# Order of the three weight loads of an item wider than 128 rows

## The chip, the cores and the metric

The kernel runs on one core of one Trainium2 chip. The metric is the device time of one execution in microseconds (us), lower is better. Before the change the runs took 2010.52 us in the median of three (2009.96 to 2015.63).

## What is computed

One decoder layer over 1024 tokens of 1024 float32 values: a token mixer (a state-space branch and a windowed attention branch), a layer norm, a mixture of experts, a layer norm. The change touches the mixture of experts alone. There, each token picks 8 of 64 experts, and each expert e does for its tokens

```
def swiglu(x, w_gate, w_up, w_down):
    return (jax.nn.silu(x @ w_gate) * (x @ w_up)) @ w_down

    def expert_block(acc, blk):
        e, rows, g = blk
        yb = swiglu(x2[rows], w_gate[e], w_up[e], w_down[e])
        return acc.at[rows].add(yb * g[:, None].astype(x2.dtype)), None
```

`w_gate[e]` and `w_up[e]` are 1024x256, `w_down[e]` is 256x1024: three matrices of 1 MB each in float32.

## The kernel before

The last part of the kernel, the function `experts` (from line 2586), works through 64 **items**. An item is one expert with all of its tokens, 96 to 192 rows, padded to one of the eight widths in `WIDTHS` (192, 160, 152, 144, 136, 128, 112, 96). The items are sorted by width, widest first; each width has a loop of its own on every engine, whose body handles two items, since every buffer exists twice (index j). Items wider than 128 rows are called wide here, the others narrow. The rows of a wide item past the 128th are its rest; they take a path of their own, in quarters of rows.

For item n, with buffer j = n mod 2:

- **SyncE** (SP) sends the weights two items ahead, in `load` (line 2658). It reads the number of the expert and issues three DMAs, one for each matrix, each after a wait that says that the buffer is free. The buffer of gate is free when the gate matmuls of item n - 2 are done, that of up when its up matmuls are done (`gu_done`). The buffer of down is read twice: by the split into a high and a low part (`lo_made`), and, for a wide item, by the matmuls of the rest, which read it unsplit (`rest_done`).
- **TensorE** (PE) does in `turn` (line 2755) for item n: gate and up matmuls (line 2770), the transposes of the rows of item n + 1 (2739, 2747), the matmuls of the rest (2786, counted by `rest_done`), the down matmuls in three passes (`mm3`, lines 92 to 94), and at the start of the next turn the small sums that give the row numbers (1934, 1937).
- **ScalarE** (ACT) applies silu (2841), then makes the high part of the down weights of item n + 1 (`split_hi`, 2821), copies half of its transposed rows (2826), and scales the results (2853 for the rest, 2859 for the main rows).
- **VectorE** (DVE) keeps the row numbers for the scatter (2907), which waits until the scatter of item n - 2 has landed, computes later row numbers and selections (1924 and others), makes the hidden values (2914 to 2918) and then the low part of the down weights of item n + 1 (2889).
- **GpSimd** (POOL) gathers the token rows of later items (1908, and 1912 for the rest) and scatters the results with an addition in DRAM (2706 for the rest, 2712 for the main rows). Scatters of two items may name the same token row, so each scatter waits until the one before it has landed.

The three loads of a wide item stand in the order gate, up, down; those of a narrow item in the order down, gate, up. SP's loads use one DMA queue (q1), the gathers and scatters of POOL another (q0); both run on the same 16 DMA engines.

Of the kernel before, what the change touches and what calls it, by code (L numbers as in the profile page):

```python
# [23 lines left out]
P = 128  # L24
# [2561 lines left out]
def experts(nc, m, cst, io, scr, it, ln2, merged, out, routing):  # L2586
# [6 lines left out]
    with ExitStack() as stack:  # L2593
        a = Memory(nc, stack, m)
        QD = D // 4
        GATE, UP, DOWN = range(3)
# [45 lines left out]
        def classes(eng):  # L2642

            return by_class([read_end(eng, n) for n in range(len(WIDTHS))])
# [8 lines left out]
        with nc.Block() as block:  # L2653
            @block.sync
            def _(sp):
                routing_sync(sp)

                def load(n, j, width):
                    e = sp.value_load(it.item_e[0:1, bass.ds(n, 1)], min_val=0, max_val=NE - 1)
                    free = [sp.snap(v) for v in (4 * (n - 2) + 2, 4 * (n - 2) + 4, 2 * (n - 2) + 2)]  # L2660
                    rest_free = sp.snap(n - 1)
                    for w in (GATE, UP, DOWN) if width > P else (DOWN, GATE, UP):
                        if w < DOWN:
                            sp.wait_ge(gu_done, free[w])
                        if w == DOWN:
                            if width > P:
                                sp.wait_ge(rest_done, rest_free)
                            sp.wait_ge(lo_made, free[w])
                        sp.dma_start(raw[j][w].unsqueeze(1), src[w][:, bass.ds(e, 1), :]).then_inc(ld[j][w], 16)

                kinds, rest_pairs, pairs = classes(sp)
                for width, first, end in kinds:
                    with sp.Fori(first, end) as i:
                        for j in range(2):
                            load(2 * (i + 1) + j, j, width)
                for name, row in (("gain", io["ln2_g"]), ("shift", io["ln2_b"])):
                    sp.dma_start(ln2[name][:, :], row.broadcast_to((P, D))).then_inc(ln2["loaded"], 16)
                for j in range(2):
                    sp.wait_ge(scattered[j], 16 * (pairs + 1))
                norm.load(sp)  # L2680
                norm.store(sp)
# [420 lines left out]
```

## Time and profile before

| | us |
|---|---|
| runs, median of three | 2010.52 |
| profiled execution, its own time | 2011.27 |
| profiled execution, span from the first to the last instruction | 2009.5 |
| PE busy | 1934.8 (96% of the span) |
| DVE busy | 1108.5 |
| ACT busy | 771.4 |
| POOL busy | 546.3 |

The stage of the experts takes the last 845 us or so of the span. The 40 slices of the page show PE at 9 tenths or more and DMA at 8 to 9 tenths in all of it except the last slice, and a granted clock of TensorE of 9 tenths or more up to there. Busy PE does not say that nothing waits: matmuls overlap in the records, so a small delay shows as a longer distance between the starts of two items rather than as idle time.

### The profile page before, as it was taken

To read this page: it belongs to the slowest core of one execution; us is meant where nothing else is said; L and a number is where in the kernel's file an instruction comes from. 1 tells how busy PE (TensorE), PEld (TensorE's weight loads), DVE (VectorE), ACT (ScalarE), POOL (GpSimd) and SP (SyncE) were. 2 spreads that over 40 slices of the span, in tenths; PEclk is the share of its full clock that TensorE was granted. 3 is DMA by queue.
4 is the path that set the end of the run, shared out by engine and by line. 5 is a ranking of instruction groups with operands and counts; after the bars stand their busy time and mean duration, and the time that the engine had idled before them with its cause. 6 is when DMAs were issued, how large, how long until landed. Compare 5 with 4: busy or idle time off the path is not lost.

```text
span 2009.5 us, 38558 instructions
## 1 busy us (share of the span) xinstructions
PE 1934.8 (96%) x12659; PEld 1677.5 (83%) x12659; DVE 1108.5 (55%) x3370; ACT 771.4 (38%) x1527; POOL 546.3 (27%) x894
## 2 busy tenths in 40 slices
PE   8999999999999999999999999999999999999991
PEld 8878889888988778888787788988988889998981
DVE  6645563565466543232657755555555556666654
ACT  3624542554244531111544033334333444343334
POOL 7465665000022300000100233433444442222210
PEclk9999999999999999999999999999999999999996
DMA  4522212212333521110431489999999999999995
GB/s 165 120 79 64 75 48 74 64 48 64 90 104 109 143 63 47 47 47 16 141 128 63 175 295 309 313 329 315 313 324 331 333 326 367 368 374 340 344 339 191
DMA packets 173655, 376.11 MB, mean 187 GB/s; under 512 B 24852, under 2 KB 115892, under 8 KB 148720
## 3 DMA queue, kind: packets, MB, share of 16 engines
q1 hardware_dynamic: 147568, 307.58, 42.5%
q0 software_dynamic: 25408, 67.16, 14.8%
q8 instruction: 58, 0.95, 0.2%
q14 instruction: 45, 0.37, 0.1%
q10 hardware_dynamic: 576, 0.05, 0.0%
HBM read 322.05 MB, written 63.14 MB: 192 GB/s over the span
## 4 chain that ended last, share of the span: by engine, by line
PE 36%; DMA 11%; DVE 2%; ACT 2%; issue 1%; DVEq 0%; POOLq 0%; POOL 0%; SPq 0%; ACTq 0%
PE ps_gu L2770 18%; DMA scr_acc<-y_main,out_idx 8%; PE ps_ye L92 2%; PE ps_ye L94 2%; PE ps_ye L93 2%; PE ps_gu L2739 2%; PE ps_wo L92 2%; PE ps_ye L2786 2%; PE ps_wo L94 2%; PE ps_wo L93 2%; DMA w_raw<-in_exp_w_up 1%; DMA wo_raw<-in_w_out 1%; DMA x_main<-scr_x,idx 1%; PE ps_xt L2747 0%; PE ps_xt L1934 0%
## 5 line engine op out<-in xcount | busy, mean ns | idle before, releaser
L2770 PE MATMUL ps_gu<-xe,w_raw 128*128 128x136 f32 (+7 forms) x4096 | 504.1, 284 | 1.6 <-DMA w_raw<-in_exp_w_up 1.6
L2770 PEld LDWEIGHTS ps_gu<-xe,w_raw 128*128 128x128 f32 x4096 | 492.5, 191 | 2.2 <-DMA w_raw<-in_exp_w_up 1.9
L2712 POOL DMA_INDIRECT scr_acc<-y_main,out_idx x64 | 99.6, 1556 | 277.8 <-DMA scr_acc<-y_main,out_idx 147.6
L1192 ACT ACTIVATE w_raw_first<-w_raw_first,o_stage 128x128 f32<-128x128 f32 (+1 forms) x192 | 86.4, 450 | 199.2 <-DVE o_stage L1138 198.4
L2889 DVE TENSOR_TENSOR w_lo<-w_raw,w_hi 128x1024 fp32r<-128x1024 f32 x128 | 150.4, 1216 | 2.2 <-ACT w_hi L2821 2.2
L2821 ACT ACTIVATE w_hi<-w_raw 128x1024 fp32r<-128x1024 f32 x128 | 128.0, 1048 | 35.7 <-DMA w_raw<-in_exp_w_down 35.3
L2859 ACT ACTIVATE y_main<-ps_ye,gate 128x512 f32<-128x512 f32 (+2 forms) x128 | 88.1, 688 | 115.8 <-PE ps_ye L94 115.8
L2706 POOL DMA_INDIRECT scr_acc<-y_rest,out_idx x38 | 66.7, 1756 | 216.5 <-ACT y_rest L2853 203.0
L2841 ACT ACTIVATE e_silu<-ps_gu 128x128 f32<-128x128 f32 (+7 forms) x128 | 36.1, 282 | 208.5 <-PE ps_gu L2770 177.6
L2914 DVE TENSOR_TENSOR e_h<-e_silu,ps_gu 128x128 f32<-128x128 f32 (+7 forms) x128 | 37.2, 290 | 138.3 <-PE ps_gu L2770 135.7
L92 PE MATMUL ps_ye<-w_hi,e_h_hi 128*128 128x512 f32 (+2 forms) x256 | 107.0, 418 | 0.4 <-DVE e_h_lo L2918 0.2
L1924 DVE TENSOR_SCALAR e_sel<-e_slots,e_place 128x256 bf16<-128x256 bf16 (+1 forms) x520 | 105.5, 282 | 0.0
L94 PE MATMUL ps_ye<-w_hi,e_h_lo 128*128 128x512 f32 (+2 forms) x256 | 100.3, 392 | 0.0
L93 PE MATMUL ps_ye<-w_lo,e_h_hi 128*128 128x512 f32 (+2 forms) x256 | 100.0, 391 | 0.0
L1350 POOL TENSOR_TENSOR o_stage<-o_stage,att_wts 128x512 f32<-128x512 f32 x8 | 8.8, 1098 | 295.0 <-DVE att_wts L1340 295.0
L1908 POOL DMA_INDIRECT x_main<-scr_x,idx x64 | 68.6, 1071 | 74.4 <-issue 48.8
L1089 PE MATMUL ps_mixer<-merged,w_raw_first 128*128 128x64 f32 x560 | 85.4, 260 | 1.1 <-DVE w_raw_first L1146 1.1
L1089 PEld LDWEIGHTS ps_mixer<-merged,w_raw_first 128*128 128x128 f32 x560 | 77.7, 191 | 10.4 <-ACT w_raw_first L1201 1.8
L1151 DVE COPY o_stage<-ps_mixer 128x64 f32<-128x64 f32 x192 | 42.5, 221 | 75.6 <-PE ps_mixer L1089 75.2
L92 PE MATMUL ps_mixer<-v_w_hi,xT_hi 128*128 128x512 f32 x192 | 79.6, 415 | 2.5 <-DVE merged L916 2.3
L907 DVE TENSOR_TENSOR v_w_lo<-v_w_raw,v_w_hi 128x512 fp32r<-128x512 f32 x48 | 33.4, 697 | 83.3 <-ACT v_w_hi L903 83.3
L92 PE MATMUL ps_mixer<-xT_hi,w_hi_first 128*128 128x512 f32 x192 | 78.3, 408 | 0.7 <-ACT states L607 0.7
(518 smaller groups left out, 4686.4 us busy)
## 6 DMA issues: line engine op xcount, KB each, us to landing
w_raw<-in_exp_w_gate SPq DMA_DIRECT2D x64, 1024.0 KB
w_raw<-in_exp_w_up SPq DMA_DIRECT2D x64, 1024.0 KB
w_raw<-in_exp_w_down SPq DMA_DIRECT2D x64, 1024.0 KB
w_raw_first<-in_w_in SPq DMA_DIRECT2D x24, 512.0 KB
v_w_raw<-in_w_in SPq DMA_DIRECT2D x48, 256.0 KB
scr_att<-o_stage SPq DMA_DIRECT2D x16, 264.0 KB, 2.9
att_prev<-scr_att SPq DMA_DIRECT2D x16, 264.0 KB, 4.2
merged<-in_x_cols SPq DMA_DIRECT2D x8, 512.0 KB, 8.5
```

The costliest lines, as they stand in the source:

```text
L92: eng.matmul(out, lh, rh, start=first, stop=False, skip_group_check=True)
L93: eng.matmul(out, lh, rl, start=False, stop=False, skip_group_check=True)
L94: return eng.matmul(out, ll, rh, start=False, stop=last, skip_group_check=True)
L1089: ins = pe.matmul(ps_o[:, w % 2, 0:DH], probs_T[:, w % 2, P * j:P * j + P], v_cur[:, kb, P * hp + DH * h2:P * hp + DH * h2 + DH], start=(j ...
L1192: act.activation(probs[:, w % 2, 0:n], probs[:, w % 2, 0:n], ACT.Exp, scale=-1.0, bias=o_stage[:, blk, at + 1:at + 2], accum_out=o_stage[: ...
L1908: pool.indirect_dma_start(out=self.x_main[j][0:rows, :], out_offset=None, in_=self.x_rows[0], in_offset=bass.IndirectOffsetOnAxis(ap=self. ...
L1924: ins = dve.tensor_scalar(self.sel[:, s, 0:slots], self.slots[:, 0:slots], self.place[:, s:s + 1], None, ALU.is_equal)
L2712: pool.indirect_dma_start(out=acc_rows[0], out_offset=bass.IndirectOffsetOnAxis(ap=out_idx[j][0:rows, 0:1], axis=0), in_=y_main[j][0:rows, ...
L2770: ins = pe.matmul(ps_gu[:, 2 * w + c, 0:width], w3(raw[j][w])[:, k, P * c:P * c + P], xT[:, k, 0:width], start=(k == 0), stop=(k == KD - 1))
L2821: act.activation(piece_of(hi[j], piece), piece_of(raw[j][DOWN], piece), ACT.Copy).then_inc(hi_made, 1)
L2859: act.activation(y_main[j][0:rows, 512 * half:512 * half + 512], ps_y[0:rows, half, :], ACT.Copy, scale=gate[j][0:rows, 0:1]).then_inc(y_e ...
L2889: tt(piece_of(lo[j], piece), piece_of(raw[j][DOWN], piece), piece_of(hi[j], piece).bitcast(F32), ALU.subtract).then_inc(lo_made, 1)
```

## The change

For a wide item, too, the loads are issued in the order down, gate, up. Each load keeps the waits that it had.

```
                     rest_free = sp.snap(n - 1)
-                    for w in (GATE, UP, DOWN) if width > P else (DOWN, GATE, UP):
+                    for w in (DOWN, GATE, UP):
                         if w < DOWN:
                             sp.wait_ge(gu_done, free[w])
                         if w == DOWN:
```

(The lines after these are as before: for a wide item down waits for `rest_done`, then for `lo_made`, and each load is one `dma_start` behind its waits.)

## Rows read from the trace of the kernel before

**Rows 1.** Windows: length, busy times of the engines (instructions), PE clock, DMA share, GB/s
```profile
1475.00:1650.00 175.00, 175.00 (x1595) 155.55 (x1594) 100.42 (x384) 69.87 (x121) 74.94 (x56) 1.00 0.98 322
1655.00:1810.00 155.00, 154.64 (x1284) 144.10 (x1283) 97.49 (x389) 61.20 (x97) 37.85 (x29) 1.00 1.02 371
```

**Rows 2.** Chain of waits: start, length, what; gate and up matmuls of wide items
```profile
1394.37 7.95 PE ps_gu L2770 x64
1407.74 7.95 PE ps_gu L2770 x64
...
1629.88 7.52 PE ps_gu L2770 x64
1642.83 7.52 PE ps_gu L2770 x64
```

**Rows 3.** Groups by line and form: gate and up matmuls, 64 an item
```profile
L2770 PE MATMUL ps_gu<-xe,w_raw 128*128 128x136 f32 x896 | 107.2, 280 | 0.0
L2770 PE MATMUL ps_gu<-xe,w_raw 128*128 128x144 f32 x640 | 80.9, 287 | 0.0
```

**Rows 4.** Timeline of SP, the last wide items: start, length, queue, line, transfer
```profile
1646.81 0.33 SPq L2669 DMA_DIRECT2D w_raw<-in_exp_w_gate  x1
1650.38 0.33 SPq L2669 DMA_DIRECT2D w_raw<-in_exp_w_up  x1
1652.62 2.10 SPq L2669 DMA_DIRECT2D w_raw<-in_exp_w_down  x2
```

**Rows 5.** Timeline of ACT: the split that waited for that down load
```profile
1661.52 2.01 ACT L2821 ACTIVATE w_hi<-w_raw 128x1024 fp32r<-128x1024 f32 x2 [1.97 <-DMA w_raw<-in_exp_w_down]
```

**Rows 6.** Windows of 1 us before that down load is issued
```profile
1649.00:1650.00 1.00, 1.00 (x11) 1.00 (x10) 0.51 (x2) 1.00 (x2) 0.00 (x0) 1.00 1.04 213
1650.00:1651.00 1.00, 1.00 (x11) 1.00 (x11) 0.55 (x3) 0.72 (x2) 0.00 (x0) 1.00 1.02 377
1651.00:1652.00 1.00, 1.00 (x16) 0.54 (x18) 1.00 (x3) 0.64 (x2) 0.00 (x0) 1.00 1.02 410
1652.00:1653.00 1.00, 1.00 (x11) 0.57 (x4) 1.00 (x2) 0.43 (x1) 0.00 (x0) 1.00 0.97 389
```

**Rows 7.** Timeline of POOL: two main scatters and the rest scatter between them
```profile
1644.03 1.58 POOL L2712 DMA_INDIRECT scr_acc<-y_main,out_idx  x1 [1.26 <-ACT y_main L2859]
...
1653.91 1.79 POOL L2706 DMA_INDIRECT scr_acc<-y_rest,out_idx  x1 [5.60 <-ACT y_rest L2853]
1656.97 1.58 POOL L2712 DMA_INDIRECT scr_acc<-y_main,out_idx  x1 [1.27 <-ACT y_main L2859]
```

**Rows 8.** Line 2712 from 1200 to 1650 us (wide items): issue to landing
```profile
DMA to landing us min/median/max: 6.2/6.5/7.8
```

**Rows 9.** Line 2712 from 1655 to 1950 us (narrow items): issue to landing
```profile
DMA to landing us min/median/max: 9.2/10.1/11.5
```

**Rows 10.** Chain of waits, narrow items: scatters of which each releases the next
```profile
1680.65 10.87 DMA scr_acc<-y_main,out_idx
1692.61 10.15 DMA scr_acc<-y_main,out_idx
```

**Rows 11.** Timeline of DVE in a wide item: from the kept row numbers to the hidden values
```profile
1641.20 0.16 DVE L2907 COPY out_idx<-idx 128x3 int32<-128x3 int32 x1
...
1642.86 0.16 DVE L1947 TENSOR_TENSOR e_idx_f<-ps_xt,e_neg_slot 128x3 f32<-128x3 f32 x1 [1.44 <-PE ps_xt L1937]
...
1648.66 0.30 DVE L2914 TENSOR_TENSOR e_h<-e_silu,ps_gu 128x136 f32<-128x136 f32 x1 [2.06 <-PE ps_gu L2770]
```

**Rows 12.** Timeline of PE: gate and up matmuls of narrow items, the first and the last
```profile
1655.42 7.39 PE L2770 MATMUL ps_gu<-xe,w_raw 128*128 128x128 f32 x64
1666.50 7.39 PE L2770 MATMUL ps_gu<-xe,w_raw 128*128 128x128 f32 x64
...
1951.03 3.81 PE L2770 MATMUL ps_gu<-xe,w_raw 128*128 128x96 f32 x32 [0.45 <-DMA w_raw<-in_exp_w_up]
...
1958.11 7.28 PE L2770 MATMUL ps_gu<-xe,w_raw 128*128 128x96 f32 x64
```

**Rows 13.** Chain of waits: the load that ended the wait at 1951.03
```profile
1931.31 19.68 DMA w_raw<-in_exp_w_up
```

More of the change, by code:

```diff
@@ L2661, in load @@
                     rest_free = sp.snap(n - 1)
-                    for w in (GATE, UP, DOWN) if width > P else (DOWN, GATE, UP):
+                    for w in (DOWN, GATE, UP):
                         if w < DOWN:
```

## The prediction

> **What bounds the kernel now.** I read the windows first, then the chain of waits, then the timelines of SP, POOL and DVE in one wide item. The windows over the wide items show PE busy for all of 175.00 us [rows 1], and the chain of waits goes from one item's matmuls to the next item's on PE alone: an item of width 144 takes 1407.74 - 1394.37 = 13.37 us, one of width 136 takes 1642.83 - 1629.88 = 12.95 us [rows 2]. So where the change acts, PE sets the time. But the DMA engines stand close behind it: their share is 0.98 at 322 GB/s with wide items, 1.02 at 371 GB/s with narrow ones [rows 1]. In the narrow items the chain runs through scatters of which each waits for the one before [rows 10], and near the end PE waits 0.45 us for an up load that took 19.68 us to land [rows 12, 13]. A wide item has some DMA time to spare, a narrow one has none.
>
> **What moves.** No instruction is added or taken out: 3 loads for each of 36 wide items, as before. What moves is when they are issued. Call T the issue of down, 1652.62 in the rows; before, gate was issued at 1646.81, T - 5.8, and up at 1650.38, T - 2.2 [rows 4] (the row at T holds two issues; the second is the down of the first narrow load turn). Down waits for the matmuls of the rest, which PE does behind gate and up. Moving it to the front of SP's queue can't make that wait end sooner, so down is issued at T as before, and gate and up, whose buffers have long been free, now stand behind it. With 0.33 us an issue [rows 4] and a little for the waits, they go at about T + 0.4 and T + 0.8: gate 6.2 us later, up 3.0 us later. Nothing but the loads of the next items is behind them on SP. Down gets the queue to itself.
>
> *Does a late gate or up stop PE?* T is 1652.62 - 1642.83 = 9.8 us into its item. The item two places on starts its gate matmuls 2 x 12.95 - 9.8 = 16.1 us after T among wide items [rows 2], and at the passage to narrow ones at 1666.50, 13.9 us after T [rows 12]; up is needed half a matmul block (3.7 us) later. The three loads are 3.15 MB, and all that the DMA engines carry in a 136 item is 322 GB/s x 12.95 us = 4.17 MB. At the 371 GB/s of the narrow items [rows 1] that is 11.2 us; add 0.8 for the issues, and the last load is in by about T + 12, gate by about T + 9. Both are in time, by some 5 us at the passage. Cost on PE in the wide items: 0. Without that cover it would be the lateness itself, once an item.
>
> *Does an earlier down help?* Down landed 8.9 us after T, and ACT waited 1.97 us for it [rows 5]. ACT has slack there: PE shows no idle time in these items. The gain is 0 to begin with; nothing on the path waits for the down weights.
>
> *What is handed to the narrow items.* This is the term I cost above zero. Between 1649 and 1653 the DMA engines moved 0.213 + 0.377 + 0.410 + 0.389 = 1.39 MB [rows 6]. Most of it was gate and up of the item two on; this is now sent after T, so the narrow items begin with more weights outstanding. At most it is all of the 1.39 MB, and at least what stands over the 213 GB/s of the first window, 1.39 - 0.85 = 0.54 MB. At 371 GB/s that is 1.5 to 3.7 us of DMA time. If the DMA engines never rest in the narrow items, the lag is carried through to the last up load, where PE has no slack at all [rows 12, 13], and the time grows by as much. If they have gaps there, it fades to 0. The share of 1.02 [rows 1] speaks for the first, so I keep most of it: +2.5 us, with ends 0 and +3.7.
>
> Sum: 0 (wide items) + 0 (down earlier) + 2.5 (lag at the end) = +2.5 us. The profiled execution took 2011.27 us (span 2009.5 and 1.8 around it), so it becomes 2013.8; against the median of the runs, 0.75 lower, it is **2013.0 us**. Anything within 0.3% of 2010.52, that is 6.0 us, I call no change, since a measurement of this kernel can hardly tell it.
>
> **Rival 1: the scatters become the bound (slower).** In wide items a main scatter lands 6.5 us after its issue [rows 8], in narrow ones 10.1, at most 11.5 [rows 9]. One reason may be that the scatter of a wide item, issued 1656.97 - 1652.62 = 4.35 us after T [rows 4, 7], now finds down alone in the load queue, most of it moved; with the change it finds up to 3 MB there, as in the narrow items. POOL's cycle is then: landing L, 1.09 us until the next issue (1680.65 + 10.87 = 1691.52, then 1692.61 [rows 10]), 1.79 us for the rest scatter [rows 7], then the main scatter: L + 2.9. Until L = 12.95 - 2.9 = 10.05 nothing comes later than now. Past that POOL falls behind in each item of width 136, of which there are 896/64 = 14, and past 10.5 in those of width 144 too, of which there are 640/64 = 10 [rows 3]. It takes 1.44 + 2.06 + some 0.8 = 4.3 us of lag until DVE, which keeps the row numbers behind the landing of the scatter two items back, makes the hidden values late for PE [rows 11]. At L = 10.1 the lag is 14 x 0.05 = 0.7 us: no cost. At 10.87 it is 14 x 0.82 + 10 x 0.40 = 15.5, less 4.3: +11 us. At 11.5 it is 14 x 1.45 + 10 x 1.03 = 30.6, less 4.3: +26 us. Against it: the rest of the cycle, from about T + 12 on, has no weights in it, and the median of the narrow items is just at the edge. The mechanism decides from L = 10.4 on (14 x 0.35 = 4.9).
>
> The Trainium skill has a rule that makes this rival stronger: in "DMA: Bandwidth & Descriptors", section "Queues, rings and completion order", it says that each DMA engine takes turns between the queues that have work, a packet from each. By it, a scatter is slowed by loads being present, not by how many are queued, so wide scatters would take the 10.1 us of the narrow ones, and the sum stays where it is; with the 11.5 us it would be 26 us longer. The rows agree in direction (6.5 against 10.1), but no row here separates presence from number.
>
> **Rival 2: it fades.** The extra backlog is worked off in gaps of the narrow items: +0, 2010.5 us. For it: from one 1 us window to the next the rate goes between 213 and 410 GB/s with the share near 1 [rows 6], so a share of 1 doesn't prove a full queue, and 4 us of backlog has 300 us to vanish. Against it: 19.68 us from issue to landing near the end is a long queue [rows 13].
>
> **Rival 3: faster.** Loads in a block overlap the slow scatters better, the DMA engines win time, and the narrow items lose their stalls. The stalls there are bounded: from 1655.42 to 1958.11 are 302.7 us for 27 item distances [rows 12]. Undisturbed distances are 11.08 us (1666.50 - 1655.42 [rows 12]) for the 14 items of width 128 and at most that for the 13 after them, so at least 302.7 - 27 x 11.08 = 3.5 us are stalls, and perhaps 5 if the narrower items are quicker by a tenth of a us. Taking away 5 gives 2005.5 us, still within 0.3%. There is no larger gain to be had, since PE does all of its work in any order.
>
> **How the numbers follow.** Forecast (lag carried to the end, 0 to +4 us): 0.50. It fades: 0.22. Rival 1 at a visible cost (+6 us or more): 0.20. Faster through fewer stalls: 0.08. Slower by over 0.3% is rival 1 and a small part of the forecast, where the lag is larger than its bounds: 0.22. Faster by over 0.3% needs more than the stalls hold: 0.03. The rest, 0.75, is no change. The range goes from 2008.0, inside rival 3, to 2022.0, which takes in rival 1 up to an L of 10.9.
>
> **What would show it right or wrong.** SP's timeline has the three loads of a wide item within 1 us of each other, down at the same place in the item as before. The chain of waits in wide items is PE alone, at 13.37 and 12.95 us an item. ACT's waits for down in wide items are gone. The main scatters of wide items take 8 to 10 us to land. In the narrow items the loads of the last items land 1.5 to 3.7 us later against their issue, and PE's waits for up grow from 0.45 us. It is wrong if the distance of wide items grows or DVE waits there for a scatter (rival 1), or if the waits near the end are as before (rival 2) or gone (rival 3).

## The result

The kernel after took 2015.18 us in the median of twelve runs (2010.53 to 2018.67), the kernel before 2010.59 beside it. The ratio is 1.0019 (95%: 1.0012 to 1.0027), that is +3.8 us (2.4 to 5.4), while the two medians lie 4.6 us apart; below, the ratio counts. It is slower, as forecast, by 3.8 us where the sum said 2.5, 2015.18 us where it said 2013.0, and within the 0.3% that I call no change. The profiled execution took 2015.08 us, with a span of 2013.4 us.

Windows of the kernel after over wide and over narrow items (columns as in [rows 1]). PE is still full in the first, and the DMA engines carry a little more there:

```profile
1475.00:1650.00 175.00, 175.00 (x1595) 155.55 (x1594) 103.73 (x383) 69.67 (x122) 74.12 (x56) 1.00 1.00 329
1655.00:1810.00 155.00, 154.24 (x1272) 142.37 (x1271) 95.46 (x385) 60.70 (x96) 38.72 (x29) 1.00 1.02 372
```

Timeline of SP, the loads that answer to [rows 4]. The three loads go within 1.1 us, down first, and down is nearly at the same place, 10.0 us into its item (1652.88 - 1642.87) where it was 9.8; the fourth is the first narrow turn's:

```profile
1652.88 0.33 SPq L2669 DMA_DIRECT2D w_raw<-in_exp_w_down  x1
1653.40 0.33 SPq L2669 DMA_DIRECT2D w_raw<-in_exp_w_gate  x1
1653.91 0.33 SPq L2669 DMA_DIRECT2D w_raw<-in_exp_w_up  x1
1655.43 0.33 SPq L2669 DMA_DIRECT2D w_raw<-in_exp_w_down  x1
```

Timeline of PE, gate and up matmuls of wide items. The distances are 13.37 and 12.94 us, as in [rows 2]:

```profile
1394.41 8.09 PE L2770 MATMUL ps_gu<-xe,w_raw 128*128 128x144 f32 x64
1407.78 2.45 PE L2770 MATMUL ps_gu<-xe,w_raw 128*128 128x144 f32 x18
...
1629.93 7.66 PE L2770 MATMUL ps_gu<-xe,w_raw 128*128 128x136 f32 x64
1642.87 2.33 PE L2770 MATMUL ps_gu<-xe,w_raw 128*128 128x136 f32 x18
```

Issue to landing of the main scatter, from 1200 to 1650 us and then from 1655 to 1950, as in [rows 8] and [rows 9]. The wide items' median went from 6.5 to 10.1 us, the narrow items' own value:

```profile
DMA to landing us min/median/max: 8.8/10.1/11.6
...
DMA to landing us min/median/max: 9.7/10.1/12.3
```

Chain of waits in items of width 136. It ran through PE alone before [rows 2] and now runs from scatter to scatter, yet at PE's pace (12.46 and 12.82 us apart):

```profile
1567.76 9.40 DMA scr_acc<-y_main,out_idx
1580.22 9.84 DMA scr_acc<-y_main,out_idx
1593.04 10.78 DMA scr_acc<-y_main,out_idx
```

VectorE now waits for scatters in the wide items. This is its line of waits from 1200 to 1655 us (total, times, longest); in the kernel before it has no such wait there:

```profile
DVE out_idx L2907 <- DMA scr_acc<-y_main,out_idx: 24.3, 29, 1.5
```

PE keeps its distances all the same. So the wide items cost nothing, and all of the loss comes after them. At the **passage**, where the narrow items begin, the last wide scatter takes 12.27 us, where the one of the kernel before took 11.52, and it is issued later too. The chain of waits of after, and behind it the line of before:

```profile
1657.63 12.27 DMA scr_acc<-y_main,out_idx
...
1670.98 10.66 DMA scr_acc<-y_main,out_idx
```
```profile
1656.97 11.52 DMA scr_acc<-y_main,out_idx
```

The timeline of DVE shows who waits for it: DVE stands idle for 3.14 us until it can keep the row numbers (line 2907), and the hidden values of that item (line 2914) come behind that in its order of work. Before, the same two waits were 1.92 and 2.18 us.

```profile
1670.01 0.17 DVE L2907 COPY out_idx<-idx 128x3 int32<-128x3 int32 x1 [3.14 <-DMA scr_acc<-y_main,out_idx]
1673.84 0.28 DVE L2914 TENSOR_TENSOR e_h<-e_silu,ps_gu 128x128 f32<-128x128 f32 x1
...
1681.86 0.17 DVE L2907 COPY out_idx<-idx 128x3 int32<-128x3 int32 x1 [3.50 <-DMA scr_acc<-y_main,out_idx]
```

And the transposes of PE, one block an item, of after and then of before: two distances of 11.61 and 11.54 us where the kernel before has 11.08 and 11.07. That is 1.0 us. Of it, 0.35 us lie between the start of the matmuls of line 2770 and the transpose at 1685.52, where PE waits for gathered rows (7.58 us against 7.23); the rest lies behind the transposes, where PE's next matmuls need the hidden values.

```profile
1662.84 1.04 PE L2739 MATMUL ps_gu<-ident,x_main 128*128 128x128 f32 x8
...
1673.91 1.04 PE L2739 MATMUL ps_gu<-ident,x_main 128*128 128x128 f32 x8
...
1685.52 1.07 PE L2739 MATMUL ps_gu<-ident,x_main 128*128 128x128 f32 x8 [0.19 <-DMA x_main<-scr_x,idx]
...
1697.06 1.04 PE L2739 MATMUL ps_gu<-ident,x_main 128*128 128x128 f32 x8
```
```profile
1673.72 1.04 PE L2739 MATMUL ps_gu<-ident,x_main 128*128 128x128 f32 x8
...
1684.80 1.04 PE L2739 MATMUL ps_gu<-ident,x_main 128*128 128x128 f32 x8
...
1695.87 1.04 PE L2739 MATMUL ps_gu<-ident,x_main 128*128 128x128 f32 x8
```

Up to 0.8 us more is lost in between and given back by 1898 us. The other 2.4 us are lost near the end. PE's timeline has five waits for weights from 1907 us on, of which three are shown; before, there were two, the one of 1.14 us that stands last here and the 0.45 of [rows 12]:

```profile
1907.52 3.83 PE L2770 MATMUL ps_gu<-xe,w_raw 128*128 128x112 f32 x32 [0.51 <-DMA w_raw<-in_exp_w_up]
...
1919.70 3.83 PE L2770 MATMUL ps_gu<-xe,w_raw 128*128 128x112 f32 x32 [0.91 <-DMA w_raw<-in_exp_w_up]
...
1950.71 7.76 PE L2770 MATMUL ps_gu<-xe,w_raw 128*128 128x96 f32 x64 [0.83 <-DMA w_raw<-in_exp_w_gate]
```
```profile
1939.80 3.81 PE L2770 MATMUL ps_gu<-xe,w_raw 128*128 128x96 f32 x32 [1.14 <-DMA w_raw<-in_exp_w_up]
```

The profile lists PE's weight loads (PEld) by themselves, and there the same waits are longer. From 1850 to 1990 us they are 3.0 + 1.3 = 4.3 us in after (first two lines: total, times, longest) and 1.9 in before (third), a difference of 2.4 us:

```profile
PEld ps_gu L2770 <- DMA w_raw<-in_exp_w_up: 3.0, 5, 1.1
PEld ps_gu L2770 <- DMA w_raw<-in_exp_w_gate: 1.3, 1, 1.3
```
```profile
PEld ps_gu L2770 <- DMA w_raw<-in_exp_w_up: 1.9, 2, 1.3
```

The chain of waits there goes through three up loads; the last answers to [rows 13] and took no longer from its issue (19.59 against 19.68 us):

```profile
1888.68 18.79 DMA w_raw<-in_exp_w_up
...
1911.37 19.78 DMA w_raw<-in_exp_w_up
...
1935.03 19.59 DMA w_raw<-in_exp_w_up
```

What was handed over can be counted. The bytes of the load queue from 1172 us to the start of the first narrow item (1655.59 us here, 1655.40 before), first of after, then of before:

```profile
q1 hardware_dynamic: 15314, 111.48, 62.9%
```
```profile
q1 hardware_dynamic: 15486, 112.81, 57.1%
```

The kernel after has moved 1.33 MB less, near the top of the forecast's 0.54 to 1.39 MB. (Counted the other way, from the start of the first narrow item to the end of the span, it has 94.03 MB to go and the kernel before 92.62, which is 1.41.)

These bytes do not stay outstanding. Counted from a transpose to the end of the span, the load queue of after has 1.45 MB more to go than that of before at the transpose that before starts at 1674 us, 0.60 at 1696, 0.43 at 1752 and 0.57 at 1898. In the same stretch PE has become 1.0 to 1.9 us later, and a gate or up load is issued only when PE has freed its buffer. So a part of the backlog has turned into lateness of PE at the passage, and some 0.6 MB of it, not 1.4, meets the last items.

### The profile page after: what moved, and what is told of

It is laid out like the page before. It is cut to its first block, busy times and chain, and to the rows that moved or that the text cites. A ratio compares the mean times of both kernels' runs of the same rounds, so it can differ in the third digit from the quotient of the medians.

```text
span 2013.4 us, 38558 instructions
## 1 busy us (share of the span) xinstructions
PE 1933.4 (96%) x12659; PEld 1675.4 (83%) x12659; DVE 1114.8 (55%) x3370; ACT 768.9 (38%) x1527; POOL 541.6 (27%) x894
## 4 chain that ended last, share of the span: by engine, by line
PE 30%; DMA 15%; DVE 2%; issue 2%; ACT 1%; POOLq 0%; POOL 0%; DVEq 0%; SPq 0%; ACTq 0%
PE ps_gu L2770 14%; DMA scr_acc<-y_main,out_idx 11%; DMA w_raw<-in_exp_w_up 3%; PE ps_wo L92 2%; PE ps_wo L93 2%; PE ps_wo L94 2%; PE ps_ye L92 2%; PE ps_ye L94 2%; PE ps_ye L93 2%; PE ps_ye L2786 2%; PE ps_gu L2739 1%; DMA x_main<-scr_x,idx 1%; ACT x_main L2991 0%; ACT x_main L2983 0%; PE ps_xt L2747 0%
## 5 line engine op out<-in xcount | busy, mean ns | idle before, releaser
L2706 POOL DMA_INDIRECT scr_acc<-y_rest,out_idx x38 | 61.6, 1621 | 251.9 <-issue 143.8
L2826 ACT ACTIVATE xe<-ps_gu 128x512 f32<-128x512 f32 (+2 forms) x63 | 36.7, 582 | 112.4 <-PE ps_gu L2739 112.4
## 6 DMA issues: line engine op xcount, KB each, us to landing
w_raw<-in_exp_w_up SPq DMA_DIRECT2D x64, 1024.0 KB, 12.2
```

## The experiments

Times come from the ratio to the kernel before, times 2010.6 us, with the 95% interval. For each kernel I also set the starts of PE's transposes against those of before, less the offset that the profile has at the start of the stage. The table is worked out from the timelines, in us of delay against before; each column is the transpose that before starts at that time:

```
                          1637   1696   1808   1898   1955 us   all runs
after                      0.0    1.0    1.8    1.0    3.4      +3.8
e1_old136                  6.9   12.2   14.2   13.0   14.5     +11.7
e2_new136                  0.0    1.4    2.0    1.3    3.5      +4.4
e3_late_same_order        22.7   25.3   24.8   24.4   26.5     +30
e4_gate_down_up            0.0    0.0    0.5    0.0    1.9      +2.6
e5_half_before             0.0    0.0   -1.3   -3.3   -5.5      -5.0
e6_half_after              0.0    3.0    2.5    0.5   -1.6      -1.8
e7_later                   0.0    5.8    5.3    4.3    6.1      +6.2
e10_pad_passage            0.0    0.9    0.8    0.7    1.4      +1.8
e11_pad_w112               0.0    0.0   -1.3   -0.2    1.7      +1.2
e12_pad2_passage           0.0    4.4    4.1    4.0    5.3      +4.8
e13_pad_w136 (see there)   8.0   12.2   12.7   12.8   14.4      -1.0
```

The passage from wide to narrow lies between the first two columns. Each row comes from one profiled execution. Up to 1775 us `e5_half_before` and `e11_pad_w112` load just what the kernel before loads: at 1696 us they agree with it to 0.1 us, at 1775 us they are 1.2 us ahead of it. So the second column is firm for one program, and in the later ones a difference of some 1.3 us can be that of two executions. (Where an expectation numbers items, it counts transposes in the timeline: the passage is at 33, the waits near the end at 54 to 58.)

### Which wide items hand the lag over

`e1_old136` has the new order in items wider than 136 and the old one in those of 136; `e2_new136` has it the other way round.

```
-                    for w in (DOWN, GATE, UP):
+                    for w in (GATE, UP, DOWN) if width == 136 else (DOWN, GATE, UP):    # e1
+                    for w in (GATE, UP, DOWN) if width > 136 else (DOWN, GATE, UP):     # e2
```

> Items of width 136 (the last 14 wide ones) keep gate, up, down; the 22 wider ones go down, gate, up. Theory (the loss is what the last wide items hand to the narrow ones): time as before, 2010.6 us, ratio 1.000 within 0.001; main scatters take 10.1 us to land only before 1470 us, and the lag of POOL is gone by 1655 us. Rival (each wide item costs a little, or the scatters' lag adds up over all wide items): 22 of 36 items changed, so some 60% of the 3.8 us, 2012.9 us.

> The other way round: only the 14 items of width 136 go down, gate, up; the 22 wider ones keep gate, up, down. Theory (the passage decides): the whole loss, +3.8 us, 2014.4 us, ratio 1.0019. Rival (all wide items share in it): 40% of it, +1.5 us, 2012.1 us.

`e2_new136` took +4.4 us (2.6 to 6.2): the last 14 wide items make the whole loss. `e1_old136` was to cost nothing, and took +11.7 us (8.8 to 14.3). That expectation was plainly wrong. The scatters of its items of width 136 (from 1505 to 1650 us), under the order of before:

```profile
DMA to landing us min/median/max: 7.7/10.9/12.2
```

In the kernel before it is 6.2/6.7/7.1 in the same window. Only what came ahead differs. My reading is that the items of 144, in the new order, left POOL behind, and that it didn't catch up. From the chain, each of these scatters released the next:

```profile
1531.24 12.18 DMA scr_acc<-y_main,out_idx
...
1546.40 10.93 DMA scr_acc<-y_main,out_idx
...
1560.31 11.61 DMA scr_acc<-y_main,out_idx
```

The distance of the first two is 15.2 us, above the 12.94 of an item, and PE lost 6.9 us in these items and 5.3 at the passage. This is rival 1 of the prediction, L above 10.4, though in a kernel that mixes the orders, and its price is about right: with L = 10.9 in the 14 items of 136 it gives 14 x 0.85 - 4.3 = 7.6 us, where PE lost 6.9. What keeps the scatters slow was not tested by itself; the places fit this: in the kernel before a scatter goes 4.36 us behind a down load and 2.78 us ahead of the next gate load (1510.27, 1514.63 and 1517.41 us), while in `e1_old136` those that took 12.18 and 10.93 us went 0.24 and 2.46 us behind a gate load (1531.00 and 1543.94 us), so that one which comes late falls among later loads. `e13_pad_w136` below shows the same state once more.

### Late loads, and down's place among them

`e3_late_same_order` keeps gate, up, down, but all three wait for `rest_done` first, so that they go as late as in the kernel after.

```
+                    if width > P:
+                        sp.wait_ge(rest_done, rest_free)
                     for w in (GATE, UP, DOWN) if width > P else (DOWN, GATE, UP):
```

> The order gate, up, down as before, but all three wait first for the matmuls of the rest, so that gate and up are issued as late as with the change while down stands last. Theory (late gate and up cost, not the order): as with the change, +3.8 us, 2014.4 us, scatters of wide items 10 us to landing. Rival (down ahead in the queue costs, since gate and up land behind it): as before, 2010.6 us. ACT waits for down in wide items again, 1 to 4 us each, at no cost.

It took +30 us (27 to 33), and the expectation failed by its reason too. ACT's timeline in a wide item: the split waits 6.48 us for down, which now lands last, and the copy of the next item's rows stands behind it.

```profile
1398.59 2.01 ACT L2823 ACTIVATE w_hi<-w_raw 128x1024 fp32r<-128x1024 f32 x2 [6.48 <-DMA w_raw<-in_exp_w_down]
1400.50 0.58 ACT L2828 ACTIVATE xe<-ps_gu 128x512 f32<-128x512 f32 x1
```

PE's small sums follow that copy, at 1401.57 in this item with a wait on ACT:

```profile
1401.57 0.35 PE L1934 MATMUL ps_xt<-e_info,e_sel 128*128 128x6 bf16 x8 [0.84 <-ACT xe L2832]
```

From 1200 to 1655 us ACT waited 153.6 us for down, against 17.2 us in the kernel before and 1.0 us in the kernel after, and the table has 22.7 us of the loss in the wide items. So the order matters: once gate and up go late, down must be first. In the change the late loads and the new order come together, and the order is what keeps the wide items free.

`e4_gate_down_up` sends gate where it was, and only up behind down:

```
-                    for w in (DOWN, GATE, UP):
+                    for w in (GATE, DOWN, UP) if width > P else (DOWN, GATE, UP):
```

> Wide items go gate, down, up: gate is issued early as before, up 2.7 us later than before. Theory (what counts is the weights not yet moved when the narrow items begin): 377 + 410 + 389 GB/s of the last 3 us were mostly gate already, so only a part of the backlog is added: +1 us, 2011.6 us, at most +2. The wide scatters land in 7 to 9 us. Rival (any load behind the rest costs all of it): +3.8 us, 2014.4 us.

It took +2.6 us (0.8 to 4.4), above the expected +1; the interval holds that and the rival's +3.8 alike. Its scatters take 8.9 us from 1200 to 1650 (6.7 to 12.4), nothing is lost at the passage, and 1.9 us near the end. So the two losses are separate: this kernel has the one without the other. It begins the narrow items with only 0.42 MB more to load than the kernel before, by the same count to the end of the span that gives 1.41 for after, but it still has 0.44 at 1898 us, where after has 0.57. What is outstanding there goes some way with the loss behind it: 0.80, 0.57, 0.57 and 0.44 MB with 2.2, 2.4, 1.8 and 1.9 us (`e2_new136`, after, `e7_later` and this one), 0.26 and 0.18 MB with 0.7 and 1.3 us (`e10_pad_passage` and `e12_pad2_passage`). But the profile of `e13_pad_w136` loses 1.6 us with nothing outstanding.

### Less weight in the narrow items

In `e5_half_before` (orders of before) and `e6_half_after` (orders of after) an item narrower than 128 loads only the first half of its down weights and computes with what the buffer holds in the other half, so these two leave out 0.52 MB an item.

```
+                        if w == DOWN and width < P:
+                            sp.dma_start(raw[j][w][:, 0:1024].unsqueeze(1), src[w][:, bass.ds(e, 1), 0:1024]).then_inc(ld[j][w], 16)
+                        else:
                             sp.dma_start(raw[j][w].unsqueeze(1), src[w][:, bass.ds(e, 1), :]).then_inc(ld[j][w], 16)
```

> The kernel before, but in the items narrower than 128 rows only the first half of the down weights is loaded (the output isn't the reference's there): a sixth less weight traffic for the last 14 items or so, 512 KB an item, 1.4 us of DMA time each, against a queue that grew by 0.3 to 0.6 us an item. Theory (the stalls near the end come from loads that land late): the two waits for up near the end (1.14 and 0.45 us) and those of ACT for down are gone, 2009 us against 2010.6. Rival (something else delays PE there): no change.

> The same halved down loads in the items narrower than 128, with all wide items in the order down, gate, up. Of the 3.6 us lost, 1.2 stood at the item 20 places before the end and 2.4 came in the last six. Theory (two parts: 1.0 to 2.0 us from late scatters at the passage to narrow items, the rest from late loads near the end): without the second part it is 1 to 1.5 us over the kernel before with halved loads, 2010.5 us. Rival (one cause, the whole loss is handed through): 3.5 us over it, 2012.5 us. Rival (nothing stays): the same as it, 2009.

They took -5.0 us (-6.8 to -3.0) and -1.8 us (-3.6 to 0); their medians are 3.9 us apart. PE waits for no up or gate load in either. The expectation of +1 to +1.5 for the difference was wrong. By the runs alone the rival fits, a whole loss that stays (3.5). Only the two profiles speak against it: the table puts 3.0 of the 3.8 us before 1696 us, ahead of any halved load, so that it is not a lag handed through to the end. In this profile the passage costs more than in that of after:

```profile
1674.93 1.09 PE L2742 MATMUL ps_gu<-ident,x_main 128*128 128x128 f32 x8 [1.39 <-DMA x_main<-scr_x,idx]
...
1686.91 1.06 PE L2742 MATMUL ps_gu<-ident,x_main 128*128 128x128 f32 x8 [0.34 <-DMA x_main<-scr_x,idx]
```

Up to there both kernels with the new order are the same program in all that is loaded. So with the new order the passage costs 1 to 3 us from one kernel or execution to the next (1.0 in after, 1.4 in `e2_new136`, 3.0 here), and I can't give its size closer. What these two do show: the waits near the end are a matter of bytes, and go away with them; the passage is another matter, and stays.

### Later still

`e7_later` holds the three loads of item n back until the down matmuls of item n - 2 are done too, 3 us more.

```
+                    if width > P:
+                        sp.wait_ge(rest_done, rest_free)
+                        sp.wait_ge(y_done, free[DOWN])
                     for w in (DOWN, GATE, UP):
```

> Wide items in the order down, gate, up, and all three loads wait until the down matmuls of the same buffer's last item are done as well, 3 us later than with the change (T + 3). Theory (each us of lateness at the passage is handed on): another 3 us times 0.37 MB is 1.1 MB more backlog, and the loss grows from 3.8 to 6 or 7 us, 2017 us, all of it in the narrow items; gate still lands some 4 us before PE wants it. Rival (the loss is a step that comes as soon as loads stand behind the rest): 2014.4 us. Rival (wide items have no room left): over 2025 us, with PE waiting for up or DVE for scatters in wide items.

It took +6.2 us (3.8 to 8.4), as expected in size, and in the narrow items. But it isn't handed on step by step: the table has 5.8 us at the passage, 1.5 of it regained, and 1.8 lost again near the end. A gather that came late is what PE waited for:

```profile
1678.08 1.97 PE L2742 MATMUL ps_gu<-ident,x_main 128*128 128x128 f32 x8 [2.81 <-DMA x_main<-scr_x,idx]
```

### A backlog alone

The last four kernels are the kernel before, with its orders, and a copy of 1 MB within DRAM that SP sends at one point and that nobody waits for until the stage is over. (The wait there and the buffer of the copy are left out of the cut.)

```
                 for width, first, end in kinds:
+                    if width == P:          # e10; WIDTHS[-2] in e11; twice in e12; 136 in e13
+                        sp.dma_start(scr["pad"].unsqueeze(1), src[GATE][:, 0:1, :]).then_inc(padded, 16)
                     with sp.Fori(first, end) as i:
```

> The kernel before, and SP sends one copy of 1 MB from DRAM to DRAM, that nobody waits for, between its last wide loads and its first narrow loads. The orders of the loads stay as before. Theory of the prediction (the DMA engines never rest in the narrow items, so that a backlog is carried through to the last load): 1.05 MB at 371 GB/s is +2.8 us, all of it near the end, where PE waits for up. Theory that a backlog fades between the passage and item 53, as the bytes counted in the changed kernel say: 0 to +1. Theory that the loss at the passage comes from a scatter that waits among loads: a scatter of 12 us or more within two items of the copy, +0.5 to +1.2 us at items 34 and 35, and nothing else.

> The kernel before with two copies of 1 MB between the last wide and the first narrow loads, where one copy measured +1.8 us (0 to +3.6). If a backlog costs the same share of its size at any size (half of 2.8 us a MB): +3 to +4 us in all. If it is carried through whole: +5.7 us. If the first MB is what the narrow items can bear and each further one costs in full: +4.6. The last wide scatter takes over 13 us, and the passage alone loses 1.5 us or more.

One copy took +1.8 us (0 to 3.6), two took +4.8 (2.8 to 7.0). From the chains, the last wide scatter with one copy and with two; without a copy it took 11.5 us in the profile of before, and 9.9 and 10.2 us in those of `e5_half_before` and `e11_pad_w112`, which load the same up to there:

```profile
1656.83 12.91 DMA scr_acc<-y_main,out_idx
```
```profile
1656.63 15.67 DMA scr_acc<-y_main,out_idx
```

One copy gives the picture of the kernel after without its order of loads: 0.9 us at the passage, a little back, then more near the end. By these two, 1.33 MB (27% of the way from one copy, 1.05 MB, to two) would cost 1.4 + 0.27 x 3.9 = 2.5 us by the profiles and 1.8 + 0.27 x 3.0 = 2.6 by the runs. After has 3.4 and 3.8 (2.4 to 5.4). The backlog explains most of the loss, and within the intervals perhaps all. By these middle values neither "carried whole" (+2.8 and +5.7) nor "fades" (0 to +1) fits both copies; +4.6, the case in which the first MB is mostly borne and the next costs in full, is nearest. The intervals shut out only "fades", by the two copies: they leave room for any share from a half to the whole at both.

> The kernel before with the same copy of 1 MB, but ahead of the loads of the items of width 112, some 100 us before the end of the stage. If a backlog is carried to the end: +2.8 us, the same as with the copy at the passage. If it fades at a rate that the changed kernel showed (from 1.37 to 0.35 MB in some 80 us): 0 to +1. If it fades over 100 us only in part, more than with the copy at the passage, with down waits of ACT that begin before 1895 and waits of PE for up of 0.5 to 1 us in items 54 to 57.

It took +1.2 us (-0.6 to 3.0), which by itself settles nothing. Its profile is clear on the way: 1.3 us ahead of before when the copy goes, six waits for up from 1881 us on, 1.7 us behind at the end. So in this execution PE lost 3.0 us more than in the profile of before in the 150 us behind the copy, about the whole of its 2.8. The 1.3 us ahead of it are not of the copy's making, so this one profile can't say how much of the 3.0 is. The windows of the kernel before say why PE waits there (columns as in [rows 1]):

```profile
1672.00:1820.00 148.00, 146.77 (x1213) 136.48 (x1212) 92.58 (x366) 57.98 (x92) 34.59 (x27) 1.00 1.02 370
1830.00:1900.00 70.00, 69.81 (x582) 63.99 (x581) 45.79 (x186) 27.18 (x44) 16.42 (x14) 1.00 1.03 342
1900.00:1960.00 60.00, 58.42 (x479) 53.17 (x477) 34.63 (x127) 22.83 (x37) 11.63 (x10) 1.00 1.00 339
```

With items of 112 rows the full DMA engines move 342 GB/s and not 370, while each item still loads its 3.15 MB of weights: in four items of 112 (1854.38 to 1898.23 us) the load queue moved 2.9 MB an item, in four of 128 (1706.94 to 1751.95) 3.2. The items there fall behind one by one, in the profile of before too: ACT's waits for down begin at 1895.63 before and at 1875.88 after. What lag an item brings along decides when PE begins to wait.

> The kernel before with one copy of 1 MB at the start of the items of width 136, 14 wide items before the passage. Theory that wide items have DMA time to spare, so that a backlog is gone before the narrow ones: 0 us (within 0.5), wide distances of 12.94 us throughout. Theory that one late scatter stays late under the old order, as in the kernel with the old order in width 136 alone: scatters of 10 us or more go on after the copy and PE loses 2 us or more in the wide items.

It took -1.0 us (-2.8 to +1.0), as the first theory has it: the wide items take up 1 MB. But the profiled execution took 2025.54 us, where the other eleven lie from 2007.8 to 2012.8, and it shows the second theory. Its scatters from 1505 to 1650 us, under the order of before:

```profile
DMA to landing us min/median/max: 9.0/10.6/12.8
```

The copy went at 1472.4 us, the scatter at 1476.24 took 12.6 us, and from then on all were late; PE had lost 8.0 us by 1637. So the wide items can run in two ways under one order, at 6.5 and at over 10 us a scatter. I saw the second once in twelve executions with this copy, and none of the 97 executions of the kernel before was above 2016.6 us. That the copy's late scatter caused the change is likely and not shown.

## Why the prediction was right or wrong

- **Wide items 0:** right. Distances are the same to 0.01 us. That gate and up arrive in time was the right test, and it was worked out well: in the median gate landed 8.8 us and up 12.2 us after their issues, so 9.3 and 13.2 us after T, where I had 9 and 12; at the passage they are wanted 13.9 and 17.6 us after it.
- **Earlier down 0, "nothing on the path waits for the down weights":** the number was right and the sentence incomplete. ACT's waits for down in the wide items did go away (17.2 us before, 1.0 after), and nothing was gained. But with late gate and up, a down behind them costs +30 us (`e3_late_same_order`). I priced down's move by the waits of before and didn't ask what it prevents.
- **Lag of +2.5 at the end:** the cause holds, and the bytes (1.33 MB) were at the top of my bounds. The loss was larger than the term, 3.8 us (2.4 to 5.4) for 2.5. The weak step is "the lag is carried through to the last up load": 1.0 of 3.4 us was lost at the first narrow items, behind a late scatter and a late gather, which I had no term for, and 0.57 MB and not the whole 1.4 was outstanding at 1898 us. That the sum came near is in part luck: two losses stand where I had one. I also read the state of before too kindly: PE waited for up not only 0.45 us but 1.14 us as well, at 1939.80. The test that I named, loads landing 1.5 to 3.7 us later against their issue, was a bad one: the load took 19.59 us and not 19.68, since SP issues it when PE frees the buffer, and a late PE moves the issue too.
- **Rival 1:** L came out at 10.1, its median case, where I had named 8 to 10, and its rule "no cost at 10.1" held. One of my signs of being wrong did come, DVE waiting for scatters in the wide items (29 times, at most 1.5 us): as a sign it was too strict, since the same rival allows 4.3 us of lag before PE feels it. The chain of waits in wide items, which I had said would be PE alone, does run through the scatters now; POOL's cycle is L + 2.9, as worked out (the chain has one landing at 1645.80 + 8.85 = 1654.65 and the next main scatter at 1657.63, 2.98 later), so 13.0 to 13.1 us at 10.1 against an item of 12.94. The kernel stands at the edge, and `e1_old136` shows the fall.

  The Trainium skill, "DMA: Bandwidth & Descriptors", section "Queues, rings and completion order", has the engines take turns between queues with work. By it wide scatters would take the narrow ones' time, and the trace agrees: 10.1 and 10.1. That only the presence of loads counts is not what the runs show at the passage: 9.9 to 11.5 us, 12.91 and 15.67 us with none, one and two more MB in the load queue. More load there also lasts longer, so the two aren't at odds.
- **Rivals 2 and 3:** not seen in the time. But rival 2 has a part in it: a backlog costs nothing measurable when it comes 14 wide items ahead of the passage (`e13_pad_w136`, -2.8 to +1.0), and in the narrow items it shrinks from 1.45 to some 0.6 MB, at a price.

Open: why after loses 3.4 us where the copies would give 2.5 (inside the intervals), how large the passage is (1 to 3 us), and why `e4_gate_down_up`, with only 0.42 MB handed over, still has 0.44 MB outstanding near the end and loses 1.9 us there. No version with all of its work done was shown to beat the kernel before.

## What to carry to other kernels

A load that is sent later is free for the work it feeds if it lands in time, but its bytes go to whoever comes next: count them at the border to the next stage, and price them there, where that stage has the least slack. Where transfers are chained one behind the other and their time depends on what is beside them, look at how far their cycle is from the bound: past it, in `e1_old136`, the lateness didn't go away again for as long as the wide items lasted. When several loads are delayed together, ask which of them has the earliest reader; that one goes first.

## What was not expected of the hardware

- A scatter of 128 rows with addition took 6.5 us in the wide items of the kernel before, where it is issued 2.8 us ahead of the next load, and 10.1 us in those of the kernel after, where all three loads are issued in the 5 us ahead of it. One order of loads ran in either state: 6.2/6.7/7.1 us in the kernel before, 7.7/10.9/12.2 in `e1_old136` in the same window, with the same order of loads in these items.
- With a DMA share of 1.02 and 1.03 the same engines moved 370 GB/s from 1672 to 1820 us and 342 from 1830 to 1900. A share near 1 does not say what rate is to be had.
